# Moving layer 1's memory keys and values among the first attention units of a two-layer decoder step

### What is the reference?

```python
# layer 1 (hp: normed tokens, mem_prompt: 256 memory tokens)
mkv = rmsnorm(mem_prompt, norm_mem[1]) @ w_mem_kv[1]      # memory keys and values
q, k, v, qm = attn_project(hp, attn_w_in[0])              # 12 x 128 query columns, 256 k, 256 v, 512 qm
a = swa_prompt(q, k, v, attn_sinks[0])                    # window 128, sinks, softmax over the band
op = jnp.concatenate([a, cross_attention(qm, mk, mv)], axis=-1) @ attn_w_out[0]
# the sample group: the same with cached keys and values (cache_win_k/v, cache_mem_k/v)
xp = xp + op
xp = xp + swiglu(rmsnorm(xp, norm_ffn[1]), w_gate[1], w_up[1], w_down[1])
```

### What does the change do?

The memory's keys are made after query chunks 0 and 1, and its values after chunks 2 and 3, both with attention units between them. The feed starts after chunks 0 and 1, at one unit in 22 dense matmuls, and goes to one in 13 (even cores) or 18 (odd) once the memory queries 12 to 15 are made; it was one in 12 or 14. The feed's order is now 16 band units of the first two head groups, then the memory units with the third. Two of three staging buffers of the memory outputs move to another place, as the old one is now in use by attention, and the wait for their stores moves from the first layer 1 unit to layer 1's feed-forward.

```diff
--- before.py
+++ after.py
@@ -401,15 +401,11 @@
         for gp in range(2):
             p.dense(("k", ti, gp), 16, ("awin", gp))
     p.step("kout")
-    p.use("c", [("wmk", 1, h) for h in range(4)] + [("wmv", 1, h) for h in range(4)])
     for bi in range(core.nk + (1 if even else 0)):
         p.dense(("v", bi), 16, ("awin", 2), ("awin", 3))
         for c in range(2 * bi, min(2 * bi + 2, 16)):
             p.step("m1", c)
     p.step("vout")
-    for h in range(4):
-        mem_k(1, h)
-    mem_v(1)
 
     def l1_q(c):
         w = ("awin", 8 + c if c < 12 else c - 8)
@@ -424,10 +420,10 @@
     xs = [dict(kind="smem", l=1, ss=ss, gate="q15") for ss in two]
     band = lambda gp, jp, i: dict(kind="self", i=i, gp=gp, jp=jp, gate="q%d" % (6 * gp + 2 * jp + 1))
     sg = [[dict(kind="sself", ss=ss, gp=gp, gate="q%d" % (5, 11)[gp]) for ss in two] for gp in range(2)]
-    order = [band(0, 0, i) for i in range(8)]
-    for i in range(8):
-        order += (xs[i // 2:i // 2 + 1] if i % 2 == 0 else []) + [xb[i], band(0, 1, i)]
-    order += [band(0, 2, i) for i in range(8)] + sg[0]
+    order = [band(0, jp, i) for jp in range(2) for i in range(8)]
+    for i in range(4):
+        order += xs[i:i + 1] + xb[2 * i:2 * i + 2] + [band(0, 2, i)]
+    order += [band(0, 2, i) for i in range(4, 8)] + sg[0]
     half = len(order)
     order += [band(1, jp, i) for i in range(8) for jp in range(3)] + sg[1]
     if even:
@@ -435,10 +431,20 @@
         for k in range(1, len(xs)):
             xs[k]["pre"] = [("k", order.index(xs[k - 1]) + 1), ("v", order.index(xs[k - 1]) + 5)]
         sg[0][0]["pre"] = [("kv", order.index(xs[-1]) + 5)]
-    for c in (0, 1, 12, 13):
+    for c in (0, 1):
         l1_q(c)
-    p.load_feed(order, 12 if even else 14)
-    for c in (14, 15, 2, 3, 4, 5, 6, 7, 8, 9, 10, 11):
+    p.load_feed(order, 22)
+    p.use("c", [("wmk", 1, h) for h in range(4)])
+    for h in range(4):
+        mem_k(1, h)
+    for c in (2, 3):
+        l1_q(c)
+    p.use("c", [("wmv", 1, h) for h in range(4)])
+    mem_v(1)
+    for c in (12, 13, 14, 15):
+        l1_q(c)
+    p.every = 13 if even else 18
+    for c in (4, 5, 6, 7, 8, 9, 10, 11):
         l1_q(c)
     p.until(half - 1)
     p.half = p.n0 + half - 1
@@ -629,7 +635,7 @@
         memT = view("RB", 8 * tok, (16, 256), F32)
         memA = view("RA", 8 * tok, (16, 256), F32)
         hmem = [view("RC", 15360, (16, 256)), view("RA", 16 * tok + 8192, (16, 256))]
-        stg = [[view("RC", 23552 + 1024 * i, (256,), F32) for i in range(4)], [view("RC", 19456 + 1024 * i, (256,), F32) for i in range(3)]]
+        stg = [[view("RC", 23552 + 1024 * i, (256,), F32) for i in range(4)], [view("RK", 1024, (256,), F32) if i == 2 and not even else view("RC", 9216 + 1024 * i, (256,), F32) for i in range(3)]]
         HV = core.halves
         HT = [hv[0][1] - hv[0][0] for hv in HV]
         NB = [1 if n <= 512 else 2 for n in HT]
@@ -1002,7 +1008,6 @@
                 if n == NC0:
                     for k in ("kn", "vn") if even else ("kp", "vp"):
                         q.wait_ge((k,))
-                    stored(q, 1)
                 if n >= 4:
                     q.wait_ge(("T", n - 4))
                 if u["kind"] != "sself":
@@ -1131,6 +1136,8 @@
                     if i_ == 3:
                         if f == 4 and w == "wg":
                             q.wait_ge(("out", ("u", l, 3, 2)))
+                            if l:
+                                stored(q, 1)
                         else:
                             q.wait_ge(("sh",) + (("wg", l, f) if w == "wu" else ("wu", l, f - 2)))
                         q.wait_ge(("mm", s))
```

### What does the profiler show before the change?

The page is one execution under the profiler, slowest core; times in us unless marked ns, Lnnn a source line. Parts: engine busy times, 40 slices in busy tenths (PEclk is TensorE's granted clock), DMA queues, the critical chain, the costliest instruction groups (busy, mean ns, idle before and its releaser), DMA issues.

```text
span 2831.6 us, 54866 instructions; the slowest of 8 cores (2809.9 to 2831.6 us)
## 1 busy us (share of the span) xinstructions
PE 2708.0 (96%) x20130; PEld 1903.3 (67%) x20132; DVE 1776.8 (63%) x3373; ACT 509.4 (18%) x1396; POOL 415.4 (15%) x722
## 2 busy tenths in 40 slices
PE   4999999999999999999989888999999999999996
PEld 1556666667777777777755544566777777777773
DVE  1424433667666777776671677665666777776677
ACT  2222310300111001001141454330111000001113
POOL 0012311000000000000001666501000000000000
PEclk9989999999999999999999999999999999999999
DMA  8454548144554444444435531704544444444535
GB/s 195 96 91 82 105 60 142 25 76 75 81 85 75 75 78 80 75 83 76 75 97 106 84 58 29 133 6 75 85 80 75 77 81 74 80 80 76 86 50 127
DMA packets 90424, 232.78 MB, mean 82 GB/s; under 512 B 11488, under 2 KB 24352, under 8 KB 90144
## 3 DMA queue, kind: packets, MB, share of 16 engines
q0 software_dynamic: 71888, 204.79, 44.0%
q1 hardware_dynamic: 18272, 24.41, 3.2%
HBM read 424.80 MB, written 11.11 MB: 154 GB/s over the span
## 4 chain that ended last, share of the span: by engine, by line
PE 89%; DVE 5%; issue 2%; DMA 2%; SPq 1%; ACT 1%; POOL 0%; DVEq 0%; ACTq 0%; POOLq 0%
PE bank L747 50%; PE bank L968 37%; DMA sbe_rx<-xe 1%; PE bank L879 1%; DVE sbe_rx L1190 1%; DVE sbe_rx L1193 1%; DVE sb_st L1211 1%; DVE bank L1207 1%; SPq L1580 1%; DVE sbe_rb L1193 1%; DVE sbe_rc L1190 0%; DVE sb_st L1190 0%; ACT sbe_rc L996 0%; DMA sbe_rs<-w_mem_v 0%; ACT sbe_rn L996 0%
## 5 line engine op out<-in xcount | busy, mean ns | idle before, releaser
L1190 DVE TENSOR_TENSOR sbe_rx<-sbe_rx,bank 128x364 f32<-128x364 f32 (+1 forms) x1248 | 635.4, 528 | 159.9 <-PE bank L747 115.1
L1190 DVE TENSOR_TENSOR sbe_rc<-sbe_rc,bank 128x544 f32<-128x544 f32 (+3 forms) x528 | 365.8, 695 | 529.0 <-PE bank L968 399.6
L747 PE MATMUL bank<-sbe_ra,sbe_rs 128*128 128x364 bf16 (+2 forms) x4000 | 652.1, 319 | 6.6 <-DVE sbe_ra L1193 2.0
L747 PEld LDWEIGHTS bank<-sbe_ra,sbe_rs 128*128 128x128 bf16 x4000 | 389.6, 98 | 237.4 <-issue 25.9
L747 PE MATMUL bank<-sbe_rb,sbe_rs 128*128 128x364 bf16 (+1 forms) x3120 | 513.3, 319 | 2.2 <-issue 1.4
L996 ACT ACTIVATE sbe_rc<-bank 128x544 bf16<-128x544 f32 (+8 forms) x252 | 140.5, 560 | 1705.6 <-PE bank L968 1089.5
L747 PEld LDWEIGHTS bank<-sbe_rb,sbe_rs 128*128 128x128 bf16 x3120 | 302.7, 98 | 179.6 <-issue 12.3
L968 PE MATMUL bank<-sbe_ra,sbe_rc 128*128 128x272 bf16 x2432 | 306.5, 279 | 0.0
L968 PE MATMUL bank<-sbe_rb,sbe_rc 128*128 128x272 bf16 x2432 | 305.0, 279 | 0.0
L968 PEld LDWEIGHTS bank<-sbe_rb,sbe_rc 128*128 128x128 bf16 x2432 | 238.0, 98 | 44.0
L968 PEld LDWEIGHTS bank<-sbe_ra,sbe_rc 128*128 128x128 bf16 x2432 | 238.0, 98 | 43.7
(11 more groups left out here) (160 smaller groups left out, 2178.8 us busy)
## 6 DMA issues: line engine op xcount, KB each, us to landing
sbe_rs<-w_down POOLq DMA_DIRECT2D x62, 512.0 KB, 7.6
sbe_rs<-w_up POOLq DMA_DIRECT2D x61, 512.0 KB, 6.7
sbe_rs<-w_gate POOLq DMA_DIRECT2D x61, 512.0 KB, 6.5
sbe_rs<-conv_w_in POOLq DMA_DIRECT2D x37, 512.0 KB, 8.8
sbe_rs<-w_out_a POOLq DMA_DIRECT2D x32, 320.0 KB, 4.3
sbe_rs<-attn_w_in POOLq DMA_DIRECT2D x20, 512.0 KB, 7.1
sbe_rc<-w_gate POOLq DMA_DIRECT2D x18, 512.0 KB, 7.0
sbe_rc<-w_up POOLq DMA_DIRECT2D x18, 512.0 KB, 7.1
```

Of the source, the lines that this page charges most:

```text
L747: i = e.matmul(out, lhsT=lhs(k), rhs=rhs(k), start=k == 0, stop=k == n - 1)
L1190: return e.tensor_tensor(out=out, in0=a, in1=b, op=op)
```

### What were the times without the change?

| what | value |
|---|---|
| median of 3 runs | 2835.67 us (2832.97 to 3343.03) |
| profiled execution | 2833.13 us, span of its slowest core 2831.6 us |
| spans of the even cores (0, 2, 4, 6) | 2831.6, 2831.5, 2828.9, 2830.8 us |
| spans of the odd cores (1, 3, 5, 7) | 2819.8, 2817.4, 2819.4, 2809.9 us |
| PE busy | 2708.0 us, 96% of the span |
| DVE busy | 1776.8 us, 63% |
| ACT, POOL busy | 509.4 us (18%), 415.4 us (15%) |
| chain that ended last | PE 89%, DVE 5%, issue 2%, DMA 2% |

### What happened to the run time?

Faster: a run takes 0.56% less time than it did.

The changed kernel takes 2818.6 us (median of 4 runs, 2817.29 to 2819.06). Against the kernel before, measured beside it, the ratio is 0.9944, 95% interval 0.992 to 0.9968: faster, and by less than 2%.

The account below looks back on a forecast made before the run. The prediction took PE, with holes, to set the pace in the one stage changed; 5.1 (weight wait) + 7 (VectorE waits) + 2 (clock), about 14 us off 2831 us, gave 2822 us, 2807 to 2836 in 8 of 10 cases.

Parts of the forecast that it names:

- weight wait: Layer 1's memory values: PE's 5.1 us wait for value weights should go, as the eight memory weights load beside query work.
- waits for VectorE: Transposes among the query chunks: units at one in 22 matmuls let TensorE work cover VectorE; 7 of 11.6 us saved.
- 2 us of clock: Stretches with holes, granted clock 0.91 to 0.95: fewer holes may give back 2 us or so.
- the middle term: The second term, the transposes' waits for VectorE among the query chunks: 7 of 11.6 us taken as saved.
- two rows of 7.3 and 4.3 us: PE's waits in the transposes among the query chunks, behind two kinds of VectorE copy; together 11.6 us.
- GpSimd's double duty: It scales probabilities and issues weight loads: late weights, PE waits some 8 us in two places, 2850 us; no separate chance.
- What was to stay: Third head group's gates; even cores' 28 unit steps left at the output projection, one in 15 matmuls: those holes do not change.

### Why the sum came out near and two of its steps were wrong

The forecast was 2822 us, from 5.1 us of a weight wait, 7 us of waits for VectorE and 2 us of clock; the kernel took 2818.6, a ratio of 0.9944. The time lay in the range and the change stayed within 2%. That is in part luck: the middle term was less than half of what happened, a new wait was not foreseen at all, and the two errors largely cancelled.

**The main cause.** Most of the gain comes from unit steps of attention that no longer stand in pairs without dense matmuls between them. All transposes share one bank of PSUM, the memory that matmuls write to. So the second unit of a pair stands until VectorE has emptied the bank for the first, 1.1 to 2.8 us each time at the ends of the query chunks of the kernel before. At one step in 12 matmuls, with groups of 16, nearly every query chunk with units ends in a pair; at one in 22 none does. On core 0 the transposes' waits for VectorE fell from 30.3 to 13.7 us, and all of the 16.6 us lie ahead of the output projection.

The proof of the mechanism is the changed kernel with its first 16 units at the same mean rate, but in pairs. Where there had been no wait for VectorE, all six pairs with transposes in both steps had one of 2.4 to 2.5 us, and three steps in a row that this edit leaves at the change of the rate had 1.6 us. It took 2840.1 us. With the first rate of 12 put back there were four pairs in that stretch, three waits for VectorE of 7.6 us in all, and 2.6 us for ScalarE and GpSimd in the first pair; the ratio to the kernel before was 0.9999.

Of the 16.6 us, 3.2 lie before 1600 us, where the kernel before had two pairs, and 13.4 between there and the output projection. There it had a pair at the end of each of seven chunks, with 14.5 us of waits, and three at the end of the last with 2.5. The changed kernel has three such pairs and four at the end. One of the three waited 2.15 us, the other two lie behind the new waits below, and the four waited 2.3 us. That the rarer pairs are what saved the 13.4 us is argued from this count and from where the holes stand: no run put the rate of 12 or the old order back in that part alone. Some 3 us of it is only hidden: with the new wait below gone, the waits for VectorE there were 8.1 us instead of 4.7.

**The weight wait: right.** The forecast had TensorE's wait of 5.1 us for the memory's value weights go, as eight memory weights are no longer wanted at once. After the change no such wait is left, and with the memory work alone moved, the kernel before took 2828.9 us against 2834.3.

**The waits for VectorE: the mechanism misread, the term too small.** The forecast took them as load: more matmuls per unit would cover VectorE. It counted two rows of 7.3 and 4.3 us and took 7 as saved; it was 16.6. VectorE had not been short of time on average, being busy 197 of 331 us in the stage that the change touches (from layer 1's values to the last band unit). It is short of time only inside a pair: its copy out of the bank takes 0.76 us, but its program has the mask, the maximum and the reciprocal of other units ahead of the copy. What to read was the regular spacing of the holes, one in 15 us, and the count in the plan that makes it. The other lines of the same wait on the list (3.5, 2.4, 2.2 and 1.3 us) belonged in the sum too.

**The new wait: missed.** The sum had no term for it. The feed's new order put the sample units 4 steps apart instead of 5. The cached memory keys of the next one can only be loaded once the last one's scores are done, and the load is issued by GpSimd one step late in the plan, behind that step's scaling of probabilities: 9 us after the scores. On core 0 TensorE waited 9.2 us for these keys and 2.2 us for the cached window keys. The same kernel with these loads one step earlier had neither wait on core 0, and its stage there was 10.3 us shorter (307.7 against 318.0), on core 2 7.1 us. The forecast named GpSimd's double duty as its strongest danger, but looked for it at the weights, where cores 0, 1, 2 and 4 show no wait after the change. The Trainium skill has the mechanism, on the page "DMA: Bandwidth & Descriptors", in "Anatomy of one DMA — SWDGE (gpsimd) path": the DMA engines wait for no semaphore, the issuing engine's sequencer does so before it hands the transfer on. The trace agrees: GpSimd issued this load 9 us after its buffer was free, with three groups of scalings, one of them after 1.8 us of waiting for VectorE, in between.

**The clock: small, and mixed.** Forecast was 2 us back. TensorE's busy time in the stage, for the same matmuls, fell by 1.3 us (291.6 to 290.3). Its granted clock was 1.00 from 1500 to 1600 us and then 0.87 over the next 100, in and behind the holes of the cached keys; without those holes busy time was 287.9 us.

**What was to stay: right.** The forecast left the holes beside the output projection as they were. There 24 of the 28 unit steps left took 90.7 us before and 89.9 after, and their ten short waits for VectorE 9.0 us in both. The even cores set the end before (2831.6 us against 2819.8 at most on odd ones) and after (2817.4 against 2792.6), so the odd cores' larger gain, 24.6 us in the stage of core 1, counts for nothing.

The account of core 0: 5.1 (weights) + 16.6 (VectorE) + 1.9 (one wait each for ScalarE and GpSimd, both in the first pair) − 11.4 (cached keys) + 1.3 (clock) = 13.5 us, where the stage got 13.2 us shorter.

### What carries over to other kernels?

When side work is put in by a counter between groups of dense work, look at how the counter falls on the groups and not only at its mean: two side steps in a row serialize on whatever they share (here one PSUM bank), while one in each gap is covered. Read the spacing of the holes before their cause is put down to an engine's load. When units that reload a shared buffer are moved closer together, count from the release of the buffer to the landing of the next load, the issuing engine's own work included; a load may have to move up in the plan with them.

### What did the runs show of the hardware?

A hole of 2 us or so can cost more than its length. With unit steps in pairs, on core 0, 16 matmuls of 128x360 took 4.98 us right behind the first hole of 2.54 us, and 2.60 us elsewhere:

```profile
1531.90 4.98 PE L755 MATMUL bank<-sbe_rb,sbe_rs 128*128 128x360 bf16 x16
1629.79 2.60 PE L755 MATMUL bank<-sbe_rb,sbe_rs 128*128 128x360 bf16 x16
```

That is the lower of the clock's two levels, 1.2 instead of 2.4 GHz. Not every hole did it: behind the one of 2.49 us at 1558.47 us, three such groups took 7.55 us, as fast as before any hole (7.54 us). Over the six holes of 2.4 to 2.5 us between 1500 and 1600 us the granted clock was 0.90 instead of 1.00. With the first units of the changed kernel at one in 12 matmuls again, which makes four pairs, the stage's busy time was 5.3 us higher than in the changed kernel, beside 10.2 us of waits in those pairs. The Trainium skill describes a like pattern on the page "TensorE: Matmul & The Clock Gate", in "A second HAM failure mode: psum-queue depth-cycling": short idle spells between groups of matmuls, from cycling through PSUM, send the clock up and down between its two levels. The trace agrees, with the numbers above.
